# Two matrix units behind each lift of a block inverse, in place of one

**Trace summary.** The page is one execution under the profiler, slowest core; times in us unless marked ns, Lnnn a source line. Parts: engine busy times, 40 slices in busy tenths (PEclk is TensorE's granted clock), DMA queues, the critical chain, the costliest instruction groups (busy, mean ns, idle before and its releaser), DMA issues.

```text
span 488.2 us, 9791 instructions; the slowest of 8 cores (480.4 to 488.2 us)
## 1 busy us (share of the span) xinstructions
PE 444.0 (91%) x3595; PEld 318.4 (65%) x3595; DVE 289.2 (59%) x553; ACT 155.7 (32%) x316; POOL 145.8 (30%) x110
## 2 busy tenths in 40 slices
PE   0799999979899968997799999999998999999997
PEld 0677673758788745886568888877765455554453
DVE  1985286724889988888733366556563776740210
ACT  1960243256542233441433122222212234422010
POOL 0000100186477359866712014443330110010000
PEclk9999999989999989999955589999999999999999
DMA  7872105783114214336721113444248999941001
GB/s 162 261 213 79 45 1 111 178 239 85 18 19 144 78 51 123 130 108 199 180 77 44 47 62 93 146 139 144 87 83 333 257 257 232 335 183 57 1 3 44
DMA packets 30703, 61.61 MB, mean 126 GB/s; under 512 B 11448, under 2 KB 11840, under 8 KB 30656
## 3 DMA queue, kind: packets, MB, share of 16 engines
q1 hardware_dynamic: 26048, 44.20, 32.5%
q0 software_dynamic: 4608, 16.78, 10.9%
HBM read 58.31 MB, written 2.67 MB: 125 GB/s over the span
## 4 chain that ended last, share of the span: by engine, by line
PE 64%; DVE 15%; DMA 8%; issue 6%; ACT 3%; POOL 2%; SPq 1%; DVEq 0%; ACTq 0%; POOLq 0%
PE ps L1486 21%; PE ps L1800 9%; PE ps L1479 5%; DVE big L954 4%; PE ps L1983 3%; PE ps L1962 3%; DMA pages<-in_cache_v,ridx 2%; DMA big<-in_xT 2%; PE ps L1512 2%; PE ps L1642 2%; PE ps L1627 2%; DMA wraw<-in_w_chunks 2%; PE ps L1900 2%; DMA kwork<-xd_dram 2%; PE ps L1782 2%
## 5 line engine op out<-in xcount | busy, mean ns | idle before, releaser
L528 POOL TENSOR_TENSOR sm<-sm,half 128x8 f32<-128x8 f32 (+3 forms) x18 | 23.0, 1282 | 169.1 <-DVE sm L972 69.1
L1486 PE MATMUL ps<-whi,xhi 128*128 128x512 f32 x128 | 58.5, 457 | 3.9 <-POOL wlo L391 3.9
L1486 PE MATMUL ps<-xhi,whi 128*128 128x512 f32 x128 | 52.9, 413 | 8.8 <-DVE wlo L391 8.8
L1486 PE MATMUL ps<-wlo,xhi 128*128 128x512 f32 x128 | 53.3, 417 | 0.0
L1486 PE MATMUL ps<-whi,xlo 128*128 128x512 f32 x128 | 53.2, 416 | 0.0
L1486 PE MATMUL ps<-xhi,wlo 128*128 128x512 f32 x128 | 50.5, 394 | 0.0
L1486 PE MATMUL ps<-xlo,whi 128*128 128x512 f32 x128 | 50.4, 394 | 0.0
L391 POOL TENSOR_TENSOR wlo<-wraw,whi 128x512 fp32r<-128x512 f32 x24 | 33.4, 1423 | 26.4 <-ACT whi L657 26.4
L954 DVE SCALAR_TENSOR_TENSOR big<-vmem,cst,big 128x1024 f32<-128x1024 f32 x24 | 36.9, 1535 | 3.3 <-ACT utail L680 1.4
L1486 PEld LDWEIGHTS ps<-whi,xhi 128*128 128x128 f32 x128 | 25.5, 200 | 14.4 <-issue 10.1
L1486 PEld LDWEIGHTS ps<-xhi,whi 128*128 128x128 f32 x128 | 24.5, 191 | 15.2 <-issue 10.8
(11 more groups left out here) (378 smaller groups left out, 868.9 us busy)
## 6 DMA issues: line engine op xcount, KB each, us to landing
wraw<-in_w_chunks SPq DMA_DIRECT2D x48, 256.0 KB, 4.0
wmem<-in_w_chunks SPq DMA_DIRECT2D x16, 512.0 KB, 12.0
big<-in_xT SPq DMA_DIRECT2D x8, 512.0 KB, 9.2
wraw<-in_w_chunks SPq DMA_DIRECT2D x8, 512.0 KB, 7.5
big<-in_w_out SPq DMA_DIRECT2D x8, 512.0 KB, 12.8
big<-in_w_up_b SPq DMA_DIRECT2D x4, 512.0 KB, 12.2
xmem<-in_w_up_a SPq DMA_DIRECT2D x4, 512.0 KB, 16.6
ld_dram<-big SPq DMA_DIRECT2D x32, 16.0 KB
```

The lines of the kernel that those rows point to most:

```text
L528: return nc.gpsimd.tensor_tensor(dst, src, n, ALU.pow).then_inc(signalled(signal), 1)
L1486: ins = T.matmul(dst, left[u], right[v], start=first and i == 0, stop=last and i == 2, **more)
```

**Old kernel.**

| what | value |
|---|---|
| kernel, median of 3 runs | 490.35 us |
| the profiled execution's own time | 489.79 us |
| span of its slowest core (core 2) | 488.2 us; the eight cores 480.4 to 488.2 |
| PE busy | 444.0 us, 91% |
| DVE, ACT, POOL busy | 289.2, 155.7, 145.8 us |
| chain that ended last, by engine | PE 64%, DVE 15%, DMA 8%, issue 6% |
| core 2, 245 to 280 us | PE busy 34.05 of 35 us, granted clock 0.50 |

**Task.**

```python
h = _rms(x, w_norm)
proj = h @ w_in
aq, ak, av, az, bq, bk, bv, bz, bb, ba, ga, gb = jnp.split(proj, _split_points(), axis=-1)
...
lmat = jnp.where(strict, jnp.einsum('...id,...jd->...ij', kb, k) * decay, 0.0)
amat = lmat + jnp.eye(CHUNK, dtype=lmat.dtype)
rhs = jnp.concatenate([v * beta[..., None], kb * jnp.exp(gc)[..., None]], axis=-1)
sol = lax.linalg.triangular_solve(amat, rhs, left_side=True, lower=True, unit_diagonal=True)
...
s, o = lax.scan(step, s0, (qg, kg, u, w, qk, glast))
```

**Modification.** TensorE stops ahead of the lifts after two units of value tile 7. Its other six stand two by two behind the first three lifts, the third pair with the sample units 2 to 5 of the keys; the eight units of key tile 0 stand two by two behind the next four lifts, and nothing stands behind the last one. ScalarE and VectorE take their evictions in the new order.

```diff
 # ScalarE
             if t == OWN:
+                lift(0)
                 weights_hi(AK, 0, RIDING)
+                lift(1)
             value_tile(t)
...
-        lift(0)
-        weights_hi(AK, RIDING, RIDING + 1)
-        lift(1)
-        weights_hi(AK, RIDING + 1, KD)
+        weights_hi(AK, RIDING, KD)
+        lift(2)
         sample_row(AK)
-        lift(2)
...
 # VectorE
+        lift(2)
         sample_norm(AK, "skmean_ready")
-        lift(2)
...
 # TensorE
-        value_tile(7, 0, KD)
-        sample_units(AK, 2, RIDING)
+        value_tile(7, 0, 2)
...
-        for i in range(KD):
-            lift(i // 2, i % 2)
-            key_tile(0, i, i + 1)
+        lift(0, 0)
+        value_tile(7, 2, 4)
+        lift(0, 1)
+        value_tile(7, 4, 6)
+        lift(1, 0)
+        value_tile(7, 6, KD)
+        sample_units(AK, 2, RIDING)
+        lift(1, 1)
+        key_tile(0, 0, 2)
+        lift(2, 0)
+        key_tile(0, 2, 4)
+        lift(2, 1)
+        key_tile(0, 4, 6)
+        lift(3, 0)
+        key_tile(0, 6, KD)
+        lift(3, 1)
```

**Outcome.** New time over old: 0.9902, so faster.

The changed kernel takes 485.45 us (median of 20 runs, 481.86 to 530.65) where the kernel before took 490.31 us in its 20 runs beside it: ratio 0.9902, 95% interval 0.988 to 0.9925. (The comparison leaves out five of the 20: three in which one die ran at a lower clock, that of 530.65 us among them, and two, of 489.56 and 491.01 us, for lying over 1.5% above the fastest.) The profiled execution took 485.94 us, with a span of 484.4 us on its slowest core, now core 7.

The account below looks back on a forecast made before the run. TensorE at its lower clock was taken to bound the changed stretch; a risen clock would gain 7 to 10 us on this core, less some for other cores and a clock that may fall again, giving 484 us, range 476 to 496.

Parts of the forecast that it names:

- The lifts start no earlier and the wait grows from 3.0 to about 8 us: Ahead of the first lift: a DMA chain TensorE does not feed ends the wait, so TensorE's idle time grows to about 8 us.
- The moved work is 6 value units and 4 sample units, 5.1 us at full speed: Work taken from ahead of the wait to behind the start of the lifts: 6 x 0.68 + 1.05 = 5.1 us.
- The clock rises in the value pairs, 8 to 15 us into the stretch: Among the lifts: two units in a row give 3.2 us of dense products where there were 1.6, which may raise TensorE's clock.
- Core 2 gains 7 to 10 us: Last key unit ends near 272 to 275 us instead of 280.3; two to three units behind it gain another 2 us.
- The clock may fall again in the long lifts: Late, long lifts: a possible new fall of TensorE's clock, for which some of the 7 to 10 us gain was taken off.
- The other side, 501 us at half clock throughout: Clock stays at 1.2 GHz; moved work costs 11.6 us less about 1 us of covered waits: 501 us; chance of slower 0.25.
- The deduction for the other cores: An unsized amount taken off the 7 to 10 us gain, for cores that had less idle time before.

**Why the prediction was right, and which of its sizes were off.**

**The main cause.** The gain is TensorE's clock while the blocks of the inverses are put together. Before, every core fell to 1.2 GHz in that stretch and stayed there until the lifts were over, and the stretch took 38.4 us on average of the eight cores; after, the clock was back at 2.4 GHz 4.4 to 6.3 us behind the start of the first lift on all eight, and the stretch took 31.0 us, with 6 value units and 6 sample units more in it. On the slowest cores, core 2 before and core 7 after, it went from 40.4 to 32.3 us. The four long lifts account for 4 x (3.60 - 2.00) = 6.4 us of that, the eight key units for 12.6 - 6.6 = 6.0 us, the short lifts with the waits in them for 2.9 us and the three units behind the last lift for 1.5 us. The moved work took 2.74 + 1.59 + 1.58 us for its three pairs and 0.55 + 0.98 us for its sample units, 7.4 us in all, of that back, and a stop ahead of a later sample unit 1.6 us. The proof that it is the clock, and not work moved into waits: with eight repeated units added to the kernel before and nothing moved, it took 480.66 us against 489.52 us.

Step by step:

- *The lifts start no earlier and the wait grows from 3.0 to about 8 us.* Right on average: the first lift started at 242.1 us before and at 243.0 us after, and the wait ahead of it was 7.6 us on the slowest core, 4.9 to 9.7 us on the others. On core 4, whose lifts TensorE reached without such a wait before, they started 7.4 us earlier.
- *The moved work is 6 value units and 4 sample units, 5.1 us at full speed.* Too small: two more sample units came along, 0.55 us, and the first pair still ran mostly at half clock, 2.74 us. In place it took 7.4 us.
- *The clock rises in the value pairs, 8 to 15 us into the stretch.* Right in kind, too late in size. It rose 4.4 us behind the first lift on core 7 and 5.7 us on core 2, in or right behind the first pair.
- *Core 2 gains 7 to 10 us.* Right for the stretch, which went from 40.4 to 31.6 us, 8.8 us. The span of that core fell by 4.7 us only (488.2 to 483.5): its lifts started 2.5 us later, and the part behind the scan took 1.7 us more.
- *The clock may fall again in the long lifts.* It did not in the trace; there it was 1.00 on all eight cores. With one key unit in place of two behind the late lifts the kernel took 481.81 us, and the long lifts still took 2.00 us.
- *The other side, 501 us at half clock throughout.* It did not come about. That it can was seen with the value units put back ahead of the lifts: two cores of eight stayed at 0.50 and took 41.7 and 41.2 us.
- *The deduction for the other cores.* Too small by a little: 484 us was forecast, 485.45 us measured. That it came so near is in part luck, as the deduction had no term for the scan and none for a later start of the lifts. In the traced executions a core's stretch is 7.4 us shorter on average, the scan behind it 0.7 us longer (88.3 against 87.6 us on the median core), and the kernel gained 4.9 us.

Where the rest went is known in part. The scan's 0.7 us comes of the order at its start: nothing stands behind the last lift any more, and TensorE waits 0.4 to 0.5 us for VectorE in the first step of the scan. With four key units behind the last lift that wait was gone on all eight cores, and the scan took 87.6 us again. In the traced pair the slowest core of the changed kernel also started its lifts 4.3 us later than that of before. That is not the change: VectorE's step on the queries' products, ahead of the moved work, began at 226.7 us on the one and at 232.4 us on the other. The run with single units behind the late lifts, with the same work ahead of the first one, started its lifts at 237.2 to 244.2 us, where the changed kernel started them at 236.3 to 247.8 us.

In the 15 executions of the changed kernel that were compared the slowest core always had a mean clock (0.954 to 0.972) below the median of all cores (0.974). In seven of all 20 it was 0.948 to 0.956, which is where the traced cores of the kernel before lie, 0.941 to 0.958, whose clock stayed at 0.50 through the lifts. The rise may have failed on those cores too; this isn't in a trace, and stays open. The opposite may also occur. In three of the 15 executions of the kernel before that ran beside the experiments one core had a mean clock of 0.982 and a span of 468.2 to 471.0 us, as if the clock had not fallen there at all.

**What to carry to other kernels.**

Where small products run among large ones, read the granted clock of the stretch before counting its waits: a TensorE that was busy 34.05 of 35 us stood at half speed here. In this kernel it paid to gather large products early in the stretch, where the lifts between them are shortest, and to spread them singly only once the clock was up; the same pairs among the long lifts alone left two cores of eight at half speed. Moving work behind a long wait cost some of the gain again. With repeated products in that wait, four cores kept the clock and took 28.3 to 28.8 us to the scan, against 31.0 us on average. Ask also what else the moved work releases: here the queue of the weight loads stood 11.7 us on the slowest core until it was done.

**What the runs showed of the hardware that I had not expected.**

One and the same pattern of work ran at either clock, the one at which it was entered. One key unit behind each long lift ran at 0.50 from end to end in the kernel before, with TensorE busy 5.00 of 5.00 us, and at 1.00 from end to end where value pairs had gone ahead. Core 4 of the kernel before shows the way down; it came into the lifts at 1.00 (stretch, length, busy time of TensorE, granted clock, DMA share, GB/s):

```profile
247.00:249.00 2.00, 1.81 (x46) 1.00 0.72 199
249.00:251.00 2.00, 1.22 (x97) 1.00 0.25 88
251.00:253.00 2.00, 1.10 (x8) 0.62 0.00 0
253.00:255.00 2.00, 2.00 (x59) 0.50 0.03 8
...
270.00:275.00 5.00, 5.00 (x36) 0.50 0.00 0
```

Among the first lifts, with one unit behind each, TensorE was busy 1.1 to 1.2 of 2 us, and the clock fell; from there on TensorE was busy all the time, and the clock did not rise until the lifts were over. The Trainium skill, "TensorE: Matmul & The Clock Gate", section "What's actually happening", has the clock set by how busy the array has been recently. The way down agrees with that. The way up cannot be read off the profile's busy time: here 5.00 of 5.00 us went with 0.50, and that measurement decides.

And work that nobody needs can pay: eight units whose results are thrown away made the kernel before faster by 1.5%.
